# Hybrid decoder block, tail stage: first feed-forward block in plain float32, second output gate moved behind the projection, u2 on two engines, last residual in quarters

### What is the reference?

```python
y = jax.nn.sigmoid(gate_m) * y_m + jax.nn.sigmoid(gate_a) * y_a
h = h + gt1 * (y @ w_out[l])                         # 1024 x 1024

u2 = rmsnorm(h, g_ffn[l]) * (1.0 + sc2) + sh2
gu = u2 @ w_ffn_in[l]                                # 1024 x 5632
g_, up = gu[..., :D_FF], gu[..., D_FF:]
h = h + gt2 * ((jax.nn.silu(g_) * up) @ w_ffn_out[l])   # 2816 x 1024
return rmsnorm(h, g_final)
```

### What was edited?

- The four panels of the first feed-forward block (`PLAIN`) are no longer split: TensorE multiplies `u2` by the load buffer directly, in 8 plain float32 matmuls of 512 columns in place of 24 float32r ones. Their load buffers are freed by `w_used`. The ranks of later panels in the split slots close up, and the splits of the second block's panels stand where those of the first block stood.
- `gate(1)` runs on TensorE after the last projection matmul and before the transposes of `hn`; ScalarE copies it out after the squares.
- `turn_y(1)` stands one panel later, and the split of the second projection panel comes ahead of `mixed(1)`.
- `u2` (scale and shift of the transposed rows) is formed by VectorE for the first four column blocks and by ScalarE for the last four; the split of `u2` runs in two pieces of four and is first needed by the second block.
- The feed-forward output accumulates columns 512 to 767 in bank 3 and 768 to 1023 in bank 7, so each panel of the first 18 takes matmuls of 512, 256 and 256 columns. The last residual of columns 512 to 1023 goes in two quarters, and the squares of the last quarter are on VectorE. ScalarE issues the store of the first half itself.

```diff
 NPANEL = P_FO + FT
+PLAIN = range(P_FI, P_FI + 4)
...
 HALVES = (slice(0, BANK), slice(BANK, D))
+QUARTERS = (slice(BANK, 3 * BANK // 2), slice(3 * BANK // 2, D))
 TURN = (6.28125, 1.93500518798828125e-3, 3.0192172958656e-7)
...
+def rank(n):
+    return n - sum(p < n for p in PLAIN)
+def four_before(n):
+    return [p for p in range(n) if p not in PLAIN][-SLOTS]
...
     before = [p for p in range(n) if slot_of(p) == slot_of(n) and (slot_of(n) < RAW or (p < P_BM) == (n < P_BM))]
-    if before:
-        sp.wait_ge(m.w_lo, before[-1] + 1)
+    if before and before[-1] in PLAIN:
+        sp.wait_ge(m.w_used, before[-1] + 1)
+    elif before:
+        sp.wait_ge(m.w_lo, rank(before[-1]) + 1)
     sp.dma_start(raw(m, n), m.io.panels[n, :, 0:width(n)]).then_inc(m.raw_landed[raw_slot(n)[0]], 16)
+def raw_ready(eng, m, n):
+    eng.wait_ge(m.raw_landed[raw_slot(n)[0]], 16 * (raw_slot(n)[1] + 1))
 def split_hi(act, m, n):
-    act.wait_ge(m.raw_landed[raw_slot(n)[0]], 16 * (raw_slot(n)[1] + 1))
-    if n >= SLOTS:
-        act.wait_ge(m.w_used, n - SLOTS + 1)
-    act.activation(m.whi[:, n % SLOTS, 0:width(n)], raw(m, n), ACT.Copy).then_inc(m.w_hi, 1)
+    raw_ready(act, m, n)
+    if rank(n) >= SLOTS:
+        act.wait_ge(m.w_used, four_before(n) + 1)
+    act.activation(m.whi[:, rank(n) % SLOTS, 0:width(n)], raw(m, n), ACT.Copy).then_inc(m.w_hi, 1)
 def split_lo(dve, m, n):
-    dve.wait_ge(m.w_hi, n + 1)
-    if n >= SLOTS:
-        dve.wait_ge(m.w_used, n - SLOTS + 1)
-    dve.tensor_tensor(m.wlo[:, n % SLOTS, 0:width(n)], raw(m, n), m.whi[:, n % SLOTS, 0:width(n)],
+    dve.wait_ge(m.w_hi, rank(n) + 1)
+    if rank(n) >= SLOTS:
+        dve.wait_ge(m.w_used, four_before(n) + 1)
+    dve.tensor_tensor(m.wlo[:, rank(n) % SLOTS, 0:width(n)], raw(m, n), m.whi[:, rank(n) % SLOTS, 0:width(n)],
                       ALU.subtract).then_inc(m.w_lo, 1)
...
-    return kn(m.whi[:, n % SLOTS, 0:width(n)], k), kn(m.wlo[:, n % SLOTS, 0:width(n)], k)
+    return kn(m.whi[:, rank(n) % SLOTS, 0:width(n)], k), kn(m.wlo[:, rank(n) % SLOTS, 0:width(n)], k)
 def panel_ready(pe, m, n):
-    pe.wait_ge(m.w_lo, n + 1)
+    pe.wait_ge(m.w_lo, rank(n) + 1)
...
         hhi, hlo = alloc("hhi", [P, FT, P], F32R), alloc("hlo", [P, FT, P], F32R)
-        squares, var = alloc("squares", [P, D]), alloc("tail_var", [P, 2, 4])
+        squares, var = alloc("squares", [P, D]), alloc("tail_var", [P, 2, 5])
...
         h_ready, sq_done, var_ready, rms_ready, hn_ready = sem("h_ready"), sem("sq2_done"), sem("var2_ready"), sem("rms2_ready"), sem("hn_ready")
-        h_turned, u_ready, u_hi, u_lo = sem("h_turned"), sem("u2_ready"), sem("u2_hi"), sem("u2_lo")
+        h_turned, u_ready, u_late, u_hi, u_lo = sem("h_turned"), sem("u2_ready"), sem("u2_late"), sem("u2_hi"), sem("u2_lo")
         sig_ready, hid_ready, hid_turned, hid_hi, hid_lo = (sem(n) for n in ("sig_ready", "hid_ready", "hid_turned", "hid_hi", "hid_lo"))
         out_ready, out_stored = sem("out_ready"), sem("out_stored")
-        hg_ready, out_first = sem("hg_ready"), sem("out_first")
+        hg_ready, out_first, fo_part = sem("hg_ready"), sem("out_first"), sem("fo_part")
         block = ctx.enter_context(nc.Block("tail"))
...
                     sp.dma_start(xown[:, :], io.x[OWN * P:S, :]).then_inc(x_landed, 16)
-            for half, c in enumerate(HALVES):
-                sp.wait_ge((out_first, out_ready)[half], 1)
-                sp.dma_start(io.out[:, c], hn[:, c]).then_inc(out_stored, 16)
+            sp.wait_ge(out_ready, 1)
+            sp.dma_start(io.out[:, HALVES[1]], hn[:, HALVES[1]]).then_inc(out_stored, 16)
             sp.wait_ge(out_stored, 32)
...
                 pool.wait_ge(var_ready, i + 1)
-                pool.tensor_tensor(var[:, i, 3:4], var[:, i, 2:3], m.neghalf[:, 0:1], ALU.pow).then_inc(rms_ready, 1)
+                pool.tensor_tensor(var[:, i, 4:5], var[:, i, 3:4], m.neghalf[:, 0:1], ALU.pow).then_inc(rms_ready, 1)
...
-            for n in range(P_BM + SLOTS, P_OUT + 5):
+            for n in range(P_BM + SLOTS, P_FI):
                 split_hi(act, m, n)
...
                     gate(0, gt1)
-                if n == P_OUT:
+                if n == P_OUT + 1:
                     y_high(0)
-                if n == P_OUT + 2:
-                    gate(1, gt2)
+                if n == P_OUT + 4:
                     y_high(1)
-            for n in range(P_OUT + 5, P_FI + 2):
-                split_hi(act, m, n)
-            def sum_squares(i, half):
-                c = HALVES[half]
-                act.wait_ge(h_ready, 2 * i + half + 1)
-                act.activation(squares[:, c], h[:, c], ACT.Square, accum_out=var[:, i, half:half + 1]).then_inc(sq_done, 1)
-            sum_squares(0, 0)
-            for n in range(P_FI + 2, P_FI + 4):
-                split_hi(act, m, n)
-            sum_squares(0, 1)
-            for k in range(KT):
-                act.wait_ge(u_ready, k + 1)
-                act.activation(uhi[:, k, :], u2[:, k, :], ACT.Copy).then_inc(u_hi, 1)
+            def sum_squares(i, c, part):
+                act.wait_ge(h_ready, 2 * i + part + 1)
+                act.activation(squares[:, c], h[:, c], ACT.Square, accum_out=var[:, i, part:part + 1]).then_inc(sq_done, 1)
+            split_hi(act, m, P_FI + 4)
+            sum_squares(0, HALVES[0], 0)
+            split_hi(act, m, P_FI + 5)
+            sum_squares(0, HALVES[1], 1)
+            gate(1, gt2)
+            split_hi(act, m, P_FI + 6)
+            act.wait_ge(h_turned, 2)
+            for k in range(4, KT):
+                act.activation(u2[:, k, :], banks(m, 1)[:, (k - 4) * P:(k - 3) * P], ACT.Identity, scale=aff2[:, k:k + 1],
+                               bias=aff2[:, KT + k:KT + k + 1]).then_inc(u_late, 1)
+            act.wait_ge(u_ready, 4)
+            act.activation(uhi[:, 0:4, :], u2[:, 0:4, :], ACT.Copy).then_inc(u_hi, 1)
+            split_hi(act, m, P_FI + 7)
+            act.wait_ge(u_late, 4)
+            act.activation(uhi[:, 4:KT, :], u2[:, 4:KT, :], ACT.Copy).then_inc(u_hi, 1)
...
             for i in range(FB):
-                for n in range(P_FI + 4 * i + 4, P_FI + 4 * i + 8):
+                for n in range(P_FI + 4 * i + 4, P_FI + 4 * i + 8 if i else 0):
                     split_hi(act, m, n)
...
                 split_hi(act, m, n)
-            for half in range(2):
-                sum_squares(1, half)
+            sum_squares(1, HALVES[0], 0)
+            sum_squares(1, QUARTERS[0], 1)
             act.wait_ge(hg_ready, 1)
             act.wait_ge(rms_ready, 2)
-            act.activation(hn[:, HALVES[0]], ya[:, HALVES[0]], ACT.Copy, scale=var[:, 1, 3:4]).then_inc(out_first, 1)
+            act.activation(hn[:, HALVES[0]], ya[:, HALVES[0]], ACT.Copy, scale=var[:, 1, 4:5]).then_inc(out_first, 1)
+            act.wait_ge(out_first, 1)
+            act.dma_start(io.out[:, HALVES[0]], hn[:, HALVES[0]]).then_inc(out_stored, 16)
...
             y_low(0)
+            split_lo(dve, m, P_OUT + 1)
             mixed(1)
-            split_lo(dve, m, P_OUT + 1)
             split_lo(dve, m, P_OUT + 2)
+            split_lo(dve, m, P_OUT + 3)
             y_low(1)
-            for n in range(P_OUT + 3, P_OUT + 8):
+            for n in range(P_OUT + 4, P_OUT + 8):
                 split_lo(dve, m, n)
-            def residual(i, g, base):
-                dve.wait_ge(gt_ready, i + 1)
-                for half, c in enumerate(HALVES):
-                    dve.wait_ge(m.w_used, (P_FI, NPANEL)[i] - 2 + 2 * half)
-                    step(dve.tensor_tensor(ya[:, c], banks(m, 2, D)[:, c], g[:, c], ALU.mult))
-                    dve.tensor_tensor(h[:, c], ya[:, c], base[:, c], ALU.add).then_inc(h_ready, 1)
-                    if i == 0 and half == 0:
-                        split_lo(dve, m, P_FI)
-                if i:
-                    dve.wait_ge(tail_landed, 16)
-                    dve.tensor_tensor(ya[:, HALVES[0]], h[:, HALVES[0]], final[:, HALVES[0]], ALU.mult).then_inc(hg_ready, 1)
-                dve.wait_ge(sq_done, 2 * i + 1)
-                step(dve.tensor_scalar(var[:, i, 0:1], var[:, i, 0:1], 1.0 / D, EPS, ALU.mult, ALU.add))
-                dve.wait_ge(sq_done, 2 * i + 2)
-                dve.tensor_scalar(var[:, i, 2:3], var[:, i, 1:2], 1.0 / D, var[:, i, 0:1], ALU.mult, ALU.add).then_inc(var_ready, 1)
-                dve.wait_ge(rms_ready, i + 1)
+            def residual(bank, g, c, base):
+                step(dve.tensor_tensor(ya[:, c], bank, g[:, c], ALU.mult))
+                dve.tensor_tensor(h[:, c], ya[:, c], base[:, c], ALU.add).then_inc(h_ready, 1)
+            def mean(i, part, add):
+                return dve.tensor_scalar(var[:, i, part:part + 1], var[:, i, part:part + 1], 1.0 / D, add, ALU.mult, ALU.add)
             dve.wait_ge(x_landed, 16)
-            residual(0, gt1, xown[:, :])
+            dve.wait_ge(gt_ready, 1)
+            dve.wait_ge(m.w_used, P_FI - 2)
+            residual(banks(m, 2), gt1, HALVES[0], xown)
```

(119 more changed lines are left out.)

### What does the profiler show before the change?

How to read it: one execution, slowest core, us unless ns; L and a number is a source line. 1 busy time by engine, 2 the same in 40 slices (tenths; PEclk the granted TensorE clock), 3 DMA queues, 4 the chain that set the end, 5 groups by cost and what they waited for, 6 DMA issues and landing times. The chain is left out here.

```text
span 408.1 us, 5200 instructions; the slowest of 8 cores (403.0 to 408.1 us)
## 1 busy us (share of the span) xinstructions
PE 358.9 (88%) x1870; PEld 305.3 (75%) x1870; DVE 304.4 (75%) x444; ACT 251.0 (62%) x370; POOL 35.5 (9%) x46
## 2 busy tenths in 40 slices
PE   0463999999999999888969999989959999999993
PEld 0453788899999999566857798778747888887882
DVE  1399889679984998966674334349978999998984
ACT  2655655166563346858896823345838887887762
POOL 0169000000020000100003600000000000000000
PEclk9996899999999999999898999999968999999998
DMA  7999899995789779986000007469957999999941
GB/s 204 328 324 251 265 264 339 308 329 154 257 257 330 228 235 277 331 296 217 1 2 0 2 0 225 188 182 294 336 222 211 306 317 340 343 334 297 338 191 51
DMA packets 26572, 95.64 MB, mean 234 GB/s; under 512 B 2801, under 2 KB 2801, under 8 KB 26546
## 3 DMA queue, kind: packets, MB, share of 16 engines
q1 hardware_dynamic: 26546, 95.31, 72.9%
HBM read 94.77 MB, written 0.52 MB: 234 GB/s over the span
## 5 line engine op out<-in xcount | busy, mean ns | idle before, releaser
L169 ACT ACTIVATE whi<-raw 128x1024 fp32r<-128x1024 f32 (+2 forms) x57 | 58.4, 1036 | 46.1 <-PE ps L193 30.6
L176 DVE TENSOR_TENSOR wlo<-raw,whi 128x1024 fp32r<-128x1024 f32 (+2 forms) x57 | 67.1, 1196 | 11.9 <-ACT whi L169 11.6
L176 DVE TENSOR_TENSOR wlo<-xraw,whi 128x1024 fp32r<-128x1024 f32 x54 | 65.0, 1222 | 7.6 <-ACT whi L169 6.8
L169 ACT ACTIVATE whi<-xraw 128x1024 fp32r<-128x1024 f32 x54 | 56.5, 1058 | 13.9 <-PE ps L193 13.6
L191 PE MATMUL ps<-whi,uhi 128*128 128x296 f32 (+3 forms) x176 | 59.4, 338 | 3.2 <-DVE wlo L176 3.2
L192 PE MATMUL ps<-wlo,uhi 128*128 128x296 f32 (+3 forms) x176 | 58.9, 335 | 0.0
L193 PE MATMUL ps<-whi,ulo 128*128 128x296 f32 (+3 forms) x176 | 58.8, 334 | 0.0
L191 PE MATMUL ps<-uhi,whi 128*128 128x512 f32 (+1 forms) x96 | 35.4, 369 | 7.0 <-DVE ulo L510 7.0
L254 DVE SCALAR_TENSOR_TENSOR ada_raw<-ada_raw,csil 128x1024 f32<-128x1024 f32 x32 | 38.7, 1249 | 0.0
L191 PEld LDWEIGHTS ps<-whi,uhi 128*128 128x128 f32 x176 | 33.1, 188 | 7.2 <-DVE wlo L176 5.2
L191 PE MATMUL ps<-whi,u2hi 128*128 128x512 f32 x88 | 37.1, 422 | 1.0 <-DVE u2lo L1294 1.0
(11 more groups left out here) (262 smaller groups left out, 700.0 us busy)
## 6 DMA issues: line engine op xcount, KB each, us to landing
xraw<-in_panels SPq DMA_DIRECT2D x54, 512.0 KB, 10.5
raw<-in_panels SPq DMA_DIRECT2D x50, 512.0 KB, 8.9
ada_raw<-in_w_ada SPq DMA_DIRECT2D x16, 1024.0 KB, 9.0
gsig<-in_w_ada SPq DMA_DIRECT2D x8, 1024.0 KB, 9.0
arena<-in_x SPq DMA_DIRECT2D x4, 1024.0 KB, 12.8
ada_raw<-in_panels SPq DMA_DIRECT2D x8, 512.0 KB, 9.8
raw<-in_panels SPq DMA_DIRECT2D x4, 384.0 KB, 12.7
raw<-in_panels SPq DMA_DIRECT2D x3, 444.0 KB, 10.9
```

What stands on the lines that cost most here:

```text
L169: act.activation(m.whi[:, n % SLOTS, 0:width(n)], raw(m, n), ACT.Copy).then_inc(m.w_hi, 1)
L176: dve.tensor_tensor(m.wlo[:, n % SLOTS, 0:width(n)], raw(m, n), m.whi[:, n % SLOTS, 0:width(n)], ALU.subtract).then_inc(m.w_lo, 1)
```

### How fast was the old version?

| what | value |
|---|---|
| time, median of 3 runs | 408.74 us (408.52 to 409.75) |
| span of the profiled execution, slowest core (core 4) | 408.1 us |
| span of the other cores | 403.0 to 405.0 us |
| TensorE busy (matmul) | 358.9 us, 88% |
| VectorE busy | 304.4 us, 75% |
| ScalarE busy | 251.0 us, 62% |
| HBM traffic, mean | 234 GB/s |

### What happened to the run time?

The kernel needs nearly the same time, 0.45% less.

| | before | after |
|---|---|---|
| time, median of 9 runs | 409.75 us (408.52 to 410.22) | 407.92 us (405.52 to 409.24) |
| ratio | | 0.9955 (95% interval 0.9937 to 0.9974) |
| profiled execution | span 408.1 us on its slowest core (4) | time 408.13 us, span 406.3 us on its slowest core (5) |
| TensorE busy | 358.9 us | 359.1 us |
| VectorE busy | 304.4 us | 298.5 us |

The kernel became faster by 1.8 us, or 0.45%. 4.9 us had been forecast. The new time lies above the forecast range. In some executions the cores of one die are granted a lower clock for a while and take some 15 us longer; none of the 18 executions of this table is of that kind, but many of the experiments' are.

A forecast was written before the change was run, and what follows sets the result against it. The chain from projection to feed-forward (residual, root mean square, transposes, u2 and its split) was taken as the bound. Front 4.5, less 0.6 for narrower matmuls, plus 1.0 at the end: 4.9 us gained, 403.8 us, range 402.3 to 407.5.

The forecast's parts named there:

- the panel loads follow some 5 us earlier: Weight panel loads, needed some 5 us sooner after the change: no loss was counted from them.
- what starts earlier ends earlier: From the second feed-forward block, TensorE is busy to the end, so an earlier start was to carry through.
- The gain ahead of the second block: Projection to second feed-forward block: that block was to start near 306.8 us in place of 311.35, 4.5 us gained.
- The gate off the projection's front: Second gate, 1.95 us, leaves the projection's front; nearly full VectorE lets only about 1.0 us reach the residual.
- The clock: Ahead of the transposes, the gate shrinks TensorE's idle stretch from 3.83 to about 2.4 us; clock expected at 2.4 GHz.
- The plain matmuls: First feed-forward block: eight float32 matmuls of 512 columns take about 7.0 us at full clock, u2 keeping ahead.
- The narrower matmuls: Feed-forward output: 18 panels with one more matmul group each were to cost about 0.6 us.
- The end: After the last matmul: quarters bring the power about 0.6 us forward, two store queues give 0.4 us; 1.0 us gained.
- The forecast's own warning: First feed-forward block: if the clock falls but returns near 309 us, about 408 us; no separate chance given.

### Why the prediction missed: right mechanism in front, loads not counted behind

The forecast was 4.9 us faster (403.8 us from 408.74). Measured were 1.8 us (409.75 to 407.92 us).

**The main cause: the panel loads became the bound behind the second feed-forward block, and took back about 2.3 us on the mean of the cores.** The step that failed is the one that let the panel loads follow some 5 us earlier and put their cost at nothing, and with it the step that what starts earlier ends earlier. From the second block to the last matmul the kernel before took 89.64 us on the mean, with no stall of TensorE; after the change it took 90.85 to 93.59, mean 92.36. ScalarE waited 6.6 to 12.4 us per core for loads; before the change one core alone had waited for any, for 2.0 us. Two cores at the full clock on which TensorE had no stall (the kernel after with six small matmuls more ahead of the transposes) took 90.06 and 89.83 us for the same work.

On chips with the clock at 0.81 a panel costs TensorE 1.65 us, more than its load. There the change gave back only 0.8 us in this stretch, without any wait for a load (against a kernel before with its later loads an eighth shorter, in which no core waited for one either). With one of the six matmuls of each panel left out before and after the change, a panel of the input blocks cost TensorE 1.38 us, less than its load again, as the 1.45 us at the full clock do; the change then gave back 3.2 us, with the waits back. The gain of the change in the whole of the stage and the end fell from 3.8 to 0.2 us by this. Of that fall 2.4 us lie in the stretch of the loads. Another 1.5 us lie behind the last matmul, where VectorE is late. The stretch ahead of the second block gained 0.4 us more.

The loads were already saturated before the change: a DMA share of 0.99 and 326 GB/s, 1.61 us for a panel, against 1.45 us of TensorE per panel in the input blocks (58.15 us for 40). TensorE lived off full load buffers and drained them over some 80 us. When the second block starts, 62 panels are still to be used. Before the change 50.3 of them were still to land, so 11.7 were in stock; after it 52.5, so 9.5 were. The difference of 2.2 panels is 3.6 us of loading, of which the stock covered a part. The change starts the drain earlier, and the four buffers of the plain block are free only when TensorE has used them, where before they were free when VectorE had split them. At the full clock 3.0 panels landed during the first block before (9.0 us), and 1.8 after (7.6 us). At 0.81, with the first block split again and all else kept, 3.1 to 3.9 panels landed there, and 1.9 to 2.2 with the plain block: the hold is 1.5 of 2.4 panels there. The rest is the shorter front.

The Trainium skill ("HBM Reference", Specifications) puts the share of a core at about 358 GB/s when both cores of a pair stream; the windows show 324 to 331 GB/s over 60 us with a DMA share of 0.99 to 1.01, somewhat below it.

**The gain ahead of the second block was put at 4.5 us and was 3.7 on the mean.** Its parts:
- The gate off the projection's front: the forecast let 1.0 us of its 1.95 through. Counted from the branch projection, the output projection started 1.54 us earlier and the transposes 1.46. Right in kind, a little small.
- The clock: the forecast had it stay at 2.4 GHz, since TensorE would idle for 2.4 us only. The idle time was 1.96 us, and still the clock fell to 0.50 on five of eight cores, for 3.4 us in the plain matmuls; on three it stayed. Five took 8.2 us from the first plain matmul to the second block, three 6.5. Six small matmuls more, which cut the idle time to 0.6 us on two cores and to nothing on six, kept the clock from falling on all eight.
- This loss is not wholly hidden by the loads. The three cores with the full clock were 1.8 us quicker from the branch projection to the last matmul than the other five (128.5 and 130.3 us on the mean, with 2.6 and 2.5 us between the cores of each group), though they, too, waited for loads. A likely reason, not tested by itself: a load buffer of the plain block comes free when TensorE is done with it, so quicker matmuls bring the loads forward as well.
- Reading one core for all: the forecast used the slowest core's profile, where the clock had stood at 0.50 for 10.2 us and the first block took 9.6 us. On the other seven it stood there for 3.4 to 6.8 us and the block took 8.9 us. They reached the second block 40.6 to 41.0 us behind the start of the branch projection, not 41.8, so there was 1 us less to win.
- The plain matmuls: eight in 7.0 us was right: 6.54 us at full clock to the second block, and 0.4 us more because the first float32r matmul behind them holds the second back (0.63 us from start to start in place of 0.23).

**The narrower matmuls were to cost 0.6 us and cost nothing at the full clock.** Starts of 256-column matmuls lie 0.117 us apart on the mean, two of them 0.233, as much as one of 512. On a core at full clock without stalls the output blocks took 31.48 us, as before the change. (At 0.81 they took 35.46, and 35.19 before.)

**The end was to gain 1.0 us and gained nothing at the full clock.** The forecast measured the path from the last matmul; but VectorE, not TensorE, is the last to finish. It is busy almost without a gap from its last split on, through both steps of the first half, the multiplication by the final gain, two quarters and the last squares, so the first quarter of the last residual, which TensorE had ready at 398.2 us, waited until 399.25 (slowest core after). From last matmul to power it was 2.82 us, and 2.61 before. The two stores on two queues were issued 0.04 us apart, and from the power to the end it was 4.6 us, 4.5 before. Where TensorE was slower, at 0.81, VectorE kept up: 1.78 us from last matmul to power and 6.32 us to the end, against 2.61 and 7.36 before, a gain of 1.0 us as forecast (0.8 up to the power and 0.2 behind it, where 0.6 and 0.4 were forecast). So this step was right only for a TensorE slower than the one forecast for.

**The sum.** Of the 4.9 us forecast, 0.8 were missing ahead of the second block, 1.2 at the end, 2.3 went in stalls for loads and 0.4 behind the first float32r matmul; the matmul widths gave 0.6 back. That leaves the 0.8 us by which the two profiled executions differ. The forecast's own warning, a clock that falls and returns near 309 us and a time of about 408 us, meets the measured 407.92 us by chance: the clock was back at 300 to 302 us, and the loads took the larger part.

**What stays open:** the medians differ by 1.8 us and the two profiled executions by 0.8 from the branch projection on; the rest was not found. How the 2.3 us of load stalls divide between the hold of the four buffers and the earlier start of TensorE was not timed at the full clock; only the panels are counted. Nor was the kernel after run at the full clock with its loads made shorter, which would time the whole of the loss directly: the chips of those runs stood at 0.81.

### What carries over to other kernels?

Where a ring of loads runs at a DMA share near 1.00 and TensorE shows no stall, the buffers' stock is what hides the loads: count the panels still to land at the point where the change acts, times the length of one load, against the time left, before crediting a gain ahead of it. Using a load buffer directly saves the split but ties the buffer until the matmul is done, which costs loads in flight just when the stream is to run. A shorter path behind the last matmul is worth something only if the engine that walks it is free by then: look at what VectorE is doing there. And read the gain on several cores: the slowest may be slow by chance in just the stretch that the change improves.

### What did the runs show of the hardware?

- Whether the clock falls is not settled by one idle gap: with 1.96 us idle between the gate's matmuls and the transposes, and 0.16 us behind them, it fell on five cores and stayed on three in one execution. Over five executions with 1.6 or 1.96 us idle it fell on 22 of 40 cores; with 0.6 us or less it stayed on all eight.
- A granted clock of 0.81 held from 270 to 290 us on (on two cores from 233), in most cases to the end, on most cores of the experiments' chips, where the runs of the result had 1.00 on all eight. From the second block to the last matmul of the changed kernel this made 101.5 us out of 89.8 and 90.1. The Trainium skill ("TensorE: Matmul & The Clock Gate", Part 1) tells of a limit of 13/16 of the clock for a die once three of its cores run dense matmuls. The 0.81 of the experiments agrees; the 1.00 on all cores in the result's profiles shows that the same work does not always bring it. In one execution two cores of a die stood at 0.81 and its other two at 1.00.
- A float32r matmul right behind plain float32 ones starts the next one 0.63 us later in place of 0.23.
